# Softmax row factors of an attention kernel moved to the merge stage, and gate rows queued ahead of output weights

## The chip, the cores and the metric

The kernel runs on one core of a Trainium2 chip. The metric is the device time of one execution in microseconds (us), the median of several runs. Five engines work side by side: TensorE (PE, with its weight loads shown apart as PEld), VectorE (DVE), ScalarE (ACT), GpSimd (POOL) and SyncE (SP, which here only issues transfers). Transfers are carried by 16 DMA engines; SP and POOL each have a queue of them.

## What is computed

One layer over 2048 tokens of width 1024. One projection of the input feeds three branches: trailing-window pooling (A), causal attention with a forget-gate bias, 8 heads of 64 (B), and a state-space layer (C). Each branch is multiplied by the SiLU of its own gate path, lifted to width 1024, weighted by sigmoid gates, summed, projected and normalised.

```python
def one_block(args):
    ...
    logits = jnp.where(mask[None, None], scores + bias, -jnp.inf)
    p = jax.nn.softmax(logits, axis=-1)
    return jnp.einsum('bhqk,bkhd->bqhd', p, v.astype(jnp.float32))
...
y_b = fox_attention(zq..., zk..., zv..., zf) * jax.nn.silu(gbf)
...
merged = (gates[:, :, 0] * jnp.einsum('bsc,cd->bsd', y_a, w_up_a.astype(jnp.float32))
          + gates[:, :, 1] * jnp.einsum('bsc,cd->bsd', y_b, w_up_b.astype(jnp.float32))
          + gates[:, :, 2] * jnp.einsum('bsc,cd->bsd', y_c, w_up_c.astype(jnp.float32)))
out = jnp.einsum('bsd,de->bse', merged, w_out.astype(jnp.float32))
return layer_norm((DEEPNORM_ALPHA * x.astype(jnp.float32) + out).astype(x.dtype), ln_g, ln_b)
```

The division of the softmax by its row sum can be done at any point before the lift, since it is one factor per token and head.

## The kernel before

Everything is fp32; each operand of a product is split into a high and a low part, and three (in places two) TensorE passes stand for one fp32 product. There are three stages, each a block of five instruction streams that wait for one another only through semaphores; between two stages all engines meet.

**Stage 1** (`stage_project`) makes the branches A and C and the q, k, v rows, and writes them to DRAM scratch: `qkvT`, `silT` (SiLU gates, by channel and token) and `mixT` (branch outputs, by channel and token).

**Stage 2** (`stage_attend`) runs the 8 heads one after the other: four in a loop, three in a second loop, the last one written out. A head has 16 query tiles t of 128 tokens. Per tile PE makes scores (`queries`, L1468), DVE adds the bias and takes the row maximum (`logits`), ACT takes the exponential and its row sum (L1345), PE transposes the result in pieces of up to 512 keys (`turn`, L1491), and ACT and DVE copy the pieces to SBUF as `pt_hi` and `pt_lo`. Tiles go in pairs p = 0 to 7: after two tiles PE multiplies them by v (`values`, L1495, matmuls L1505 into `o_ps`), and then turns the reciprocal row sums of the pair into a row repeated over 64 partitions, by two transposes against the identity (L1510, one for each tile):

```python
last = pe.transpose(o_ps[0:HD, 1, a * P:(a + 1) * P],
                    row_inv[:, 2 * p + a:2 * p + a + 1].broadcast_to([P, HD]), ident[:])
```

ACT copies the lower half of `o_ps` (`low_rows`, L1313), DVE adds it (L1398) and multiplies by the repeated factors (L1400), and POOL stores the 64 x 256 result to `mixT` (`store_y`, L1262). POOL also fetches the next head's q, k, v. Between these steps PE works off the projection of the 24 gate tiles (`fill`, L1532), whose results go to `gateT`; how many of these matmuls stand in which gap is set by `fill_plan`. SP issues the gate tiles' weights and stores, and, near the end of the last head, what the merge stage needs first: three tiles of `w_up` (L1212), the first block's `mix` and `sil` rows (L1235), gate row 0 (L1237) and one half of `w_out` (L1226).

**Stage 3** (`stage_merge`) goes through 8 blocks of 256 tokens: the first, a loop of six, the last. Per block, `split_y` (L1595) multiplies `mix` by `sil` on DVE (L1604), ACT copies the product to `y_hi` (L1728), DVE makes `y_lo` (L1599). PE lifts in 8 steps d of 24 matmuls (L1886; two buffers, so that step d waits until DVE has weighted step d - 2). DVE multiplies each step by its three gate rows (L1815; `gate` has a ring of 4 buffers, one d each), sums them (L1823, L1827) and splits the sum (L1769, `m_split`). PE then projects by `w_out` (L1898 to L1913) for the two halves m of the block, and DVE and POOL finish the layer norm (`residual` L1776, `moments`, `normalise` L1805, POOL L1935 and L1937). In the first block the weights `w_up` and `w_out` are split by ACT and DVE as well. SP issues the loads of the stage in the order of its program: its queue is served in the order of issue, and its waits stand in the same stream (`m_split` before each `load_gate`, L1696).

## Time and profile before

| | us |
|---|---|
| median of 3 runs | 1944.86 |
| lowest and highest | 1942.52 and 1945.1 |
| the profiled execution | 1945.62 |
| its span, first to last instruction | 1944.1 |
| PE busy | 1915.4 (99%) |
| DVE, ACT, POOL busy | 1120.2 (58%), 708.7 (36%), 437.5 (23%) |

The profiled execution is 0.76 us above the median, and 1.5 us of it lie outside the span. Stage 1 takes the first 600 us, stage 2 ends near 1566 us, stage 3 takes the rest. A busy PE is not yet a PE at its peak: matmuls overlap, and the distance from start to start says what one costs.

### The profile page before, as it was taken

The numbers are of one execution on the slowest core, as the hardware profiler recorded it, in microseconds if no ns is written. First come the engines' busy times: TensorE is split into PE (matmuls) and PEld (weight loads), VectorE is DVE, ScalarE is ACT, GpSimd is POOL, SyncE is SP. The second block draws the span as 40 slices with busy tenths as digits, with TensorE's granted clock in tenths as the row PEclk, the third lists the DMA queues.
The fourth block names the chain that finished last, engine by engine and source line by source line (L and its number), as shares of the span: only waits on it lengthen the run. The fifth ranks groups of instructions, "written<-read, shape, count | busy, mean of one in ns | idle before, by whom it ended". The sixth has DMA issues, their size and how long they took to land. (4 is left out here: it accounts for less than half of the span.)

```text
span 1944.1 us, 30604 instructions
## 1 busy us (share of the span) xinstructions
PE 1915.4 (99%) x10596; PEld 1624.4 (84%) x10596; DVE 1120.2 (58%) x2144; ACT 708.7 (36%) x1091; POOL 437.5 (23%) x557
## 2 busy tenths in 40 slices
PE   8999999999999999999999999999999989999998
PEld 7887887888887888888888788888888878999997
DVE  5553226654245656656565665564645578777776
ACT  3111103111124555555555655554555541111110
POOL 2939910597000000000000000000000002222322
PEclk9999999999999999999999999999999999999999
DMA  7232326222522151331423415233142286556542
GB/s 193 69 96 87 108 96 197 64 97 108 151 100 93 50 140 59 86 107 49 135 67 98 164 49 145 64 88 105 49 128 66 92 259 217 165 173 171 172 119 87
DMA packets 105722, 221.73 MB, mean 114 GB/s; under 512 B 11016, under 2 KB 56760, under 8 KB 102040
## 3 DMA queue, kind: packets, MB, share of 16 engines
q1 hardware_dynamic: 92480, 164.56, 27.2%
q0 software_dynamic: 12592, 55.19, 10.4%
q10 hardware_dynamic: 576, 1.05, 0.1%
q8 instruction: 39, 0.64, 0.1%
q14 instruction: 35, 0.29, 0.1%
HBM read 155.09 MB, written 65.08 MB: 113 GB/s over the span
## 5 line engine op out<-in xcount | busy, mean ns | idle before, releaser
L1532 PE MATMUL g_ps<-x_hi,w_lo 128*128 128x512 f32 x768 | 309.3, 403 | 0.0
L1532 PE MATMUL g_ps<-x_hi,w_hi 128*128 128x512 f32 x768 | 307.7, 401 | 0.0
L1446 DVE TENSOR_TENSOR pt_lo<-t_ps,pt_hi 128x512 fp32r<-128x512 f32 (+2 forms) x320 | 192.1, 608 | 134.5 <-ACT pt_hi L1354 133.0
L1532 PE MATMUL g_ps<-x_lo,w_hi 128*128 128x512 f32 x768 | 228.0, 411 | 2.4 <-PEq L1568 1.2
L744 PE MATMUL tile_ps<-x_hi,w_hi 128*128 128x512 f32 x720 | 223.7, 392 | 0.0
L744 PE MATMUL tile_ps<-x_lo,w_hi 128*128 128x512 f32 x720 | 221.8, 389 | 0.0
L744 PE MATMUL tile_ps<-x_hi,w_lo 128*128 128x512 f32 x720 | 221.7, 389 | 0.0
L1354 ACT ACTIVATE pt_hi<-t_ps 128x512 fp32r<-128x512 f32 (+2 forms) x320 | 170.7, 534 | 134.5 <-PE t_ps L1491 130.1
L1262 POOL DMA_DIRECT2D mixT<-y_out x63 | 33.8, 536 | 746.8 <-DVE y_out L1400 746.8
L1386 DVE CUSTOM_DVE_ANT_0 s_sb<-s_ps,f_row 128x512 f32<-128x512 f32 (+2 forms) x320 | 180.5, 605 | 19.4 <-PE s_ps L1480 18.0
L1491 PE MATMUL t_ps<-ident,s_sb 128*128 128x128 f32 x1088 | 171.7, 273 | 0.6 <-DVE pt_lo L1446 0.6
L1532 PEld LDWEIGHTS g_ps<-x_hi,w_lo 128*128 128x128 f32 x768 | 145.4, 189 | 25.2
L1532 PEld LDWEIGHTS g_ps<-x_hi,w_hi 128*128 128x128 f32 x768 | 145.3, 189 | 25.0
L304 ACT ACTIVATE w_hi<-w_lo_raw 128x1024 fp32r<-128x1024 f32 x47 | 49.8, 1060 | 314.3 <-DMA w_lo_raw<-in_w_tiles 314.3
L1491 PEld LDWEIGHTS t_ps<-ident,s_sb 128*128 128x128 f32 x1088 | 133.6, 140 | 35.1 <-DVE pt_lo L1446 3.2
L744 PEld LDWEIGHTS tile_ps<-x_hi,w_hi 128*128 128x128 f32 x720 | 134.6, 188 | 29.3 <-issue 1.4
L744 PEld LDWEIGHTS tile_ps<-x_lo,w_hi 128*128 128x128 f32 x720 | 135.1, 188 | 28.2
L744 PEld LDWEIGHTS tile_ps<-x_hi,w_lo 128*128 128x128 f32 x720 | 135.1, 188 | 28.1
L1532 PEld LDWEIGHTS g_ps<-x_lo,w_hi 128*128 128x128 f32 x768 | 135.7, 190 | 26.1 <-DVE x_lo L1422 2.7
L1345 ACT ACTIVATE s_sb<-s_sb,neg_max 128x128 f32<-128x128 f32 (+15 forms) x128 | 153.4, 1198 | 9.0 <-DVE neg_max L1390 8.8
L1886 PE MATMUL u_ps<-y_hi,wu_hi 128*128 128x256 f32 x512 | 145.4, 284 | 10.3 <-DVE gate L1815 8.6
L1886 PE MATMUL u_ps<-y_lo,wu_hi 128*128 128x256 f32 x512 | 145.3, 284 | 0.0
(309 smaller groups left out, 3601.5 us busy)
## 6 DMA issues: line engine op xcount, KB each, us to landing
w_lo_raw<-in_w_tiles SPq DMA_DIRECT2D x95, 512.0 KB, 3.7
gateT<-g_out SPq DMA_DIRECT2D x96, 256.0 KB, 3.0
gate<-gateT SPq DMA_DIRECT2D x64, 384.0 KB, 4.6
qkvT<-zout SPq DMA_DIRECT2D x24, 512.0 KB, 3.4
x_lo_raw<-in_xT SPq DMA_DIRECT2D x20, 512.0 KB, 9.0
silT<-zout SPq DMA_DIRECT2D x16, 512.0 KB, 2.6
k_ll<-qkvT POOLq DMA_DIRECT2D x16, 512.0 KB, 7.1
q_st<-qkvT POOLq DMA_DIRECT2D x16, 512.0 KB, 9.2
```

The lines of the kernel that those rows point to most:

```text
L304: act.activation(w_hi[par][:], w_raw[par][:], ACT.Copy).then_inc(w_split_hi, 1)
L744: last = pe.matmul(tile_ps[par][:, c * BANK:(c + 1) * BANK], w[par][:, k, :], x[:, k, c * BANK:(c + 1) * BANK], start=(k == 0 and j == 0), ...
L1262: pool.dma_start(scr["mixT"][bass.ds(row, HD), p * 2 * P:(p + 1) * 2 * P], y_out[p % 2][:]).then_inc(y_stored, 16)
L1345: act.activation(row, row, ACT.Exp, bias=neg_max[t % 2][:], accum_out=row_sum[:, t:t + 1]).then_inc(p_ready, 1)
L1354: act.activation(pt_hi[:, k0 // P:(k0 + keys) // P, (t % 2) * P:(t % 2 + 1) * P], t_ps[n % 2][:, 0:keys].rearrange("p (k q) -> p k q", q=P ...
L1386: dve.tensor_tensor_reduce(s_sb[t % 2][:, k0:k0 + keys], s_ps[n % 3][:, 0:keys], f_row[:, k0:k0 + keys], 1.0, -3e38, ALU.subtract, ALU.max ...
L1446: dve.tensor_tensor(pt_lo[part], t_ps[n % 2][:, 0:keys].rearrange("p (k q) -> p k q", q=P), pt_hi[part].bitcast(F32), ALU.subtract).then_i ...
L1491: last = pe.transpose(t_ps[n % 2][:, a * P:(a + 1) * P], s_sb[t % 2][:, k0 + a * P:k0 + (a + 1) * P], ident[:])
L1532: mm = pe.matmul(g_ps[c][:], w[j % 2][:, k, :], x[:, k, c * BANK:(c + 1) * BANK], start=(r == 0), stop=(r == 3 * KT - 1))
L1886: mm = pe.matmul(u_ps[d % 2][:, n, :], w, y[:, k, :], start=(k == k0 and j == 0), stop=(k == k1 - 1 and j == 2))
```

## The change

In stage 2 the two transposes of each pair go, and so does DVE's product. `o_ps` goes to `mixT` without its factor. Once per head (for the last head twice: after pair 0 for tiles 0 and 1, and after pair 7) PE transposes the 128 x 16 table of reciprocals to 16 x 128, DVE copies it to SBUF (`inv_row`, 16 partitions), and one transfer writes each of its 16 rows 64 times into a new DRAM scratch `invT` (by channel of the head and token, like `mixT`), in runs of 512 bytes. POOL issues it; for the last head's tiles 2 to 15 SP does, at the head of stage 3. In stage 3 `invT` is read back, 2 x 256 KB per block, into `y_lo`, which is free between a block's lift and the next split, and DVE multiplies the `sil` rows of branch B by it (two more products per block). From the second block on `split_y` takes its groups in another order and the lift waits for all four. The last step of `normalise` moves from DVE to ACT. Two more `w_up` tiles (`late_raw`, in the place of `k_hh`) are loaded before stage 3 begins. In the first block SP issues the gate rows first, the second half of `w_out` in four pieces behind gate rows 4 to 7, and the mix rows of block 1 as soon as row 4 has been used.

```diff
-                pe.wait_ge(inv_ready, at(8, p + 1))
-                pe.sem_inc(passed)
-                for a in range(2):
-                    last = pe.transpose(o_ps[0:HD, 1, a * P:(a + 1) * P],
-                                        row_inv[:, 2 * p + a:2 * p + a + 1].broadcast_to([P, HD]), ident[:])
-                last.then_inc(o_full, 1)
+                if p == 7 or (final and p == 0):
+                    pe.wait_ge(inv_ready, at(1, 2 if final and p else 1))
+                    pe.sem_inc(passed)
+                    mm = pe.transpose(o_ps[0:Q_TILES, 1, 0:P], row_inv[:, 0:Q_TILES], ident[:])
+                mm.then_inc(o_full, 1)
...
-                dve.tensor_tensor(y[:], o_ps[0:HD, 0, :], o_low[:], ALU.add).then_inc(o_sum, 1)
-                dve.wait_ge(o_sum, at(8, p + 1))
-                dve.tensor_tensor(y[:], y[:], o_ps[0:HD, 1, :], ALU.mult).then_inc(y_ready, 1)
+                dve.wait_ge(y_free, at(9, p + (2 if last and p >= 3 else 1)))
+                dve.sem_inc(passed)
+                dve.tensor_tensor(y_out[p % 2], o_ps[0:HD, 0, :], o_low[:], ALU.add).then_inc(y_ready, 1)
+                if last and p == 0:
+                    dve.wait_ge(y_free, at(9, 2))
+                if p == 7 or (last and p == 0):
+                    dve.tensor_copy(inv_row, o_ps[0:Q_TILES, 1, 0:P]).then_inc(y_ready, 1)
...
+            def store_inv(h9, row, tiles, n):
+                pool.wait_ge(y_ready, h9 + n)
+                pool.dma_start(spread(scr, row, 0, tiles), over_rows(inv_row[0:tiles])).then_inc(y_stored, 16)
+                stored(h9 * 16 + 16 * n)
...
+    def scale(g):
+        dve.wait_ge(kept.mix_loaded[1], b * 64 + 64)
+        if g != 1:
+            dve.wait_ge(kept.mix_loaded[g], b * 32 + 32)
+        dve.tensor_tensor(kept.sil[g][:], kept.sil[g][:], group(kept.y_lo, g).bitcast(F32),
+                          ALU.mult).then_inc(kept.scaled, 1)
...
-            load_wu(EARLY)
-            for d in range(1, RING):
-                load_gate(0, d)
-                load_wu(EARLY + d)
-            load_wu(EARLY + RING)
-            load_wo(sp, kept, io["w_out"], 1)
+            load_gate(0, 1)
+            load_gate(0, 2)
+            load_wu(EARLY + LATE)
+            load_gate(0, 3)
+            for i in range(EARLY + LATE + 1, KT):
+                load_wu(i)
+            last_head = slice((HEADS - 1) * HD + 2 * P, HEADS * HD + 2 * P)
+            sp.dma_start(scr["mixT"][last_head, 14 * P:], kept.y_out[1][0:HD]).then_inc(kept.last_y_stored, 16)
+            sp.dma_start(spread(scr, (HEADS - 1) * HD, 2, Q_TILES - 2), over_rows(kept.y_out[0][HD + 2:HD + Q_TILES, 0:P])
+                         ).then_inc(kept.last_y_stored, 16)
             for c in range(NCH):
                 sp.wait_ge(kept.g_stored[c], 16 * (2 * T_GATE + 1))
-            sp.wait_ge(kept.last_y_stored, 16)
+            sp.wait_ge(kept.last_y_stored, 32)
...
                 for d in range(KT):
+                    if d == KT - 2 and not last:
+                        sp.wait_ge(lifted, b * KT + KT)
+                        load_inv(sp, kept, scr, b + 1)
                     sp.wait_ge(m_split, b * KT + (d + 1))
+                    if first and d == RING:
+                        load_mix(1)
                     if d + RING < KT:
                         load_gate(b, d + RING)
+                        if first:
+                            load_wo(sp, kept, io["w_out"], 1, (d,))
                     elif not last:
                         load_gate(b + 1, d + RING - KT)
-                if first:
-                    load_mix(1)
...
+            def normalise(b, m):
+                act.wait_ge(h_rstd, b * 10 + (5 * m + 5))
+                act.activation(x_t[m][:], x_t[m][:], ACT.Identity, scale=rstd[m][:], bias=fix[m][:]).then_inc(h_norm, 1)
```

How the instructions stand on three engines. First PE at the end of `values` for a late pair and the start of the next `turn` (`s_sb_99` is one of the two score buffers), before:

```order
L1505 MATMUL o_ps<-pt_hi,v_st 128x128
L1505 MATMUL o_ps<-pt_lo,v_st 128x128
L1507 REGISTER_ALU
L1510 MATMUL o_ps<-ident,row_inv 64x128 x2
L1485 REGISTER_ALU
L1489 REGISTER_ALU
L1491 MATMUL t_ps<-ident,s_sb_99 128x128 x4
```

and now:

```order
L1533 MATMUL o_ps<-pt_hi,v_st 128x128
L1533 MATMUL o_ps<-pt_lo,v_st 128x128
L1513 REGISTER_ALU
L1517 REGISTER_ALU
L1519 MATMUL t_ps<-ident,s_sb_99 128x128 x4
```

The two transposes and a register step of the wait before them are gone; the transposes of the scores follow the products directly.

Next SP at the head of stage 3 (`g_out_106` and `y_out_107`, `y_out_108` are store buffers, `gate_111` is ring place 0, so rows 4 and 0), before:

```order
L1681 DMA gateT<-g_out_106 128x512
L1678 DMA wu_lo_raw<-in_w_up 128x1024
L1674 DMA gate<-gateT 128x3x256
L1678 DMA wu_lo_raw<-in_w_up 128x1024
L1674 DMA gate<-gateT 128x3x256
L1678 DMA wu_lo_raw<-in_w_up 128x1024
L1674 DMA gate<-gateT 128x3x256
L1678 DMA wu_lo_raw<-in_w_up 128x1024 x2
L1587 DMA wo_raw<-in_w_out 128x2x512 x4
L1674 DMA gate_111<-gateT 128x3x256
```

and now:

```order
L1767 DMA gateT<-g_out_106 128x512
L1760 DMA gate<-gateT 128x3x256 x2
L1764 DMA wu_lo_raw<-in_w_up 128x1024
L1760 DMA gate<-gateT 128x3x256
L1764 DMA wu_lo_raw<-in_w_up 128x1024 x2
L1775 DMA mixT<-y_out_108 64x256
L1776 DMA invT<-y_out_107 14x64x128
L1760 DMA gate_111<-gateT 128x3x256
L1614 DMA wo_raw<-in_w_out 128x2x512
L1760 DMA gate<-gateT 128x3x256
L1614 DMA wo_raw<-in_w_out 128x2x512
```

Four pieces of `w_out` and two of `w_up` no longer stand ahead of gate row 4; a store of 14 x 64 rows does, and SP's wait for it.

Last DVE's `split_y` in a block of the loop (mix_87 to mix_90 and sil_91 to sil_94 are groups 0 to 3), before:

```order
L1604 TENSOR_TENSOR mix_87<-mix_87,sil_91 128x512
L1604 TENSOR_TENSOR mix_88<-mix_88,sil_92 128x512
L1599 TENSOR_TENSOR y_lo<-mix_87,y_hi 128x512
L1604 TENSOR_TENSOR mix_89<-mix_89,sil_93 128x512
L1599 TENSOR_TENSOR y_lo<-mix_88,y_hi 128x512
L1604 TENSOR_TENSOR mix_90<-mix_90,sil_94 128x512
L1599 TENSOR_TENSOR y_lo<-mix_89,y_hi 128x512
L1599 TENSOR_TENSOR y_lo<-mix_90,y_hi 128x512
L1776 SCALAR_TENSOR_TENSOR x_t_100<-x_t_100,h_ps 128x1024
```

and now:

```order
L1661 TENSOR_TENSOR mix_87<-mix_87,sil_91 128x512
L1661 TENSOR_TENSOR mix_90<-mix_90,sil_94 128x512
L1665 TENSOR_TENSOR y_lo<-mix_87,y_hi 128x512
L1665 TENSOR_TENSOR y_lo<-mix_90,y_hi 128x512
L1653 TENSOR_TENSOR sil_92<-sil_92,y_lo 128x512
L1653 TENSOR_TENSOR sil_93<-sil_93,y_lo 128x512
L1661 TENSOR_TENSOR mix_88<-mix_88,sil_92 128x512
L1661 TENSOR_TENSOR mix_89<-mix_89,sil_93 128x512
L1665 TENSOR_TENSOR y_lo<-mix_88,y_hi 128x512
L1665 TENSOR_TENSOR y_lo<-mix_89,y_hi 128x512
L1879 SCALAR_TENSOR_TENSOR x_t_100<-x_t_100,h_ps 128x1024
```

Ten operations stand where eight stood, the groups without a factor first, and the two that wait for `invT` behind them.

## Rows read from the trace of the kernel before

**Rows 1.** Page, part 1: busy us, share of the span, instructions.

```profile
PE 1915.4 (99%) x10596; PEld 1624.4 (84%) x10596; DVE 1120.2 (58%) x2144; ACT 708.7 (36%) x1091; POOL 437.5 (23%) x557
```

**Rows 2.** Groups by form: count, busy us, mean ns of one, idle before.

```profile
L1604 DVE TENSOR_TENSOR mix<-mix,sil 128x512 f32<-128x512 f32 x32 | 21.4, 686 | 5.7 <-DMA sil<-silT 5.6
L1510 PE MATMUL o_ps<-ident,row_inv 128*64 128x128 f32 x128 | 24.5, 272 | 0.0
```

**Rows 3.** Timeline of PE, end of a pair: start us, duration us, what.

```profile
1008.46 0.28 PE L1505 MATMUL o_ps<-pt_lo,v_st 128*128 128x128 f32 x1
1008.58 0.38 PE L1510 MATMUL o_ps<-ident,row_inv 128*64 128x128 f32 x2
1008.80 0.60 PE L1491 MATMUL t_ps<-ident,s_sb 128*128 128x128 f32 x4
```

**Rows 4.** Timeline of PE's weight loads at the same place.

```profile
1008.54 0.15 PEld L1510 LDWEIGHTS o_ps<-ident,row_inv 128*64 128x64 f32 x2
1008.69 0.47 PEld L1491 LDWEIGHTS t_ps<-ident,s_sb 128*128 128x128 f32 x4
```

**Rows 5.** Chain that ended last, third block of stage 3: start us, us, what.

```profile
1668.26 22.82 PE u_ps L1886 x192
...
1712.86 22.82 PE u_ps L1886 x192
```

**Rows 6.** Timeline of PE, first block of stage 3: in brackets idle before and releaser.

```profile
1566.76 0.36 PE L1886 MATMUL u_ps<-y_hi,wu_hi 128*128 128x256 f32 x1 [1.64 <-PEq L1121]
...
1592.09 0.55 PE L1886 MATMUL u_ps<-y_hi,wu_hi 128*128 128x256 f32 x1 [4.82 <-DVE gate L1815]
```

**Rows 7.** Chain that ended last, first block of stage 3.

```profile
1578.15 12.75 DMA gate<-gateT
```

**Rows 8.** Timeline of DVE, first block: gate rows 4 and 7.

```profile
1590.99 0.95 DVE L1815 SCALAR_TENSOR_TENSOR gate<-gate,u_ps 128x768 f32<-128x768 f32 x1 [4.70 <-DMA gate<-gateT]
...
1600.42 0.94 DVE L1815 SCALAR_TENSOR_TENSOR gate<-gate,u_ps 128x768 f32<-128x768 f32 x1
```

**Rows 9.** Windows: us, busy PE PEld DVE ACT POOL, PEclk, DMA share, GB/s.

```profile
1566.76:1588.76 22.00, 17.85 (x144) 17.29 (x144) 13.81 (x20) 7.58 (x10) 0.00 (x0) 1.00 0.98 332
1594.00:1596.00 2.00, 2.00 (x11) 2.00 (x11) 1.97 (x5) 1.42 (x2) 0.00 (x0) 0.50 0.74 155
1600.00:1610.00 10.00, 10.00 (x46) 8.24 (x46) 9.61 (x12) 4.03 (x5) 2.20 (x4) 1.00 0.91 290
42.00:44.00 2.00, 2.00 (x11) 1.65 (x10) 1.83 (x11) 0.00 (x0) 0.67 (x3) 1.00 1.22 105
```

**Rows 10.** DMA issues: count, KB each, median us from issue to landing.

```profile
gate<-gateT SPq DMA_DIRECT2D x64, 384.0 KB, 4.6
mix<-mixT SPq DMA_DIRECT2D x32, 256.0 KB, 4.5
mixT<-y_out POOLq DMA_DIRECT2D x63, 64.0 KB, 2.0
```

**Rows 11.** Timeline of DVE, end of stage 2.

```profile
1564.93 0.41 DVE L1400 TENSOR_TENSOR y_out<-y_out,o_ps 64x256 f32<-64x256 f32 x1
```

**Rows 12.** Timeline of DVE: last stores of a head, split and port waits of stage 3.

```profile
719.14 0.42 DVE L1398 TENSOR_TENSOR y_out<-o_ps,o_low 64x256 f32<-64x256 f32 x1
...
748.78 0.42 DVE L1398 TENSOR_TENSOR y_out<-o_ps,o_low 64x256 f32<-64x256 f32 x1 [1.79 <-ACT o_low L1313]
...
1628.49 2.50 DVE L1827 TENSOR_TENSOR gate<-gate 128x256 f32<-128x256 f32 x1
...
1672.21 0.43 DVE L1823 TENSOR_TENSOR gate<-gate 128x256 f32<-128x256 f32 x1
...
1703.33 1.22 DVE L1776 SCALAR_TENSOR_TENSOR x_t<-x_t,h_ps 128x1024 f32<-128x1024 f32 x1
```

**Rows 13.** Timeline of POOL, stage 3.

```profile
1628.25 2.46 POOL L1937 TENSOR_TENSOR x_t<-x_t,ln_b 128x1024 f32<-128x1024 f32 x1
...
1710.89 2.40 POOL L1937 TENSOR_TENSOR x_t<-x_t,ln_b 128x1024 f32<-128x1024 f32 x1
```

More of the change, by code:

```diff
@@ L1237, in _ @@
                         sp.dma_start(kept.gate0[:], gates[0][:, :, 0:BLOCK]).then_inc(kept.gate0_loaded, 16)
+                        for i in range(LATE):
+                            sp.dma_start(kept.late_raw[:, i].rearrange("p k c -> p (k c)"), io["w_up"][EARLY + i]
+                                         ).then_inc(kept.late_loaded, 16)
                     if phase == 0:
@@ L1438, in body @@
                     if t % 2 == 0 and t >= 2:
-                        output(at, t // 2 - 1)
-                    if t % 2 == 1:
+                        output(at, t // 2 - 1, last)
+                    if t == Q_TILES - 1 or (last and t == 1):
                         dve.wait_ge(p_ready, at(Q_TILES, t + 1))
-                        dve.reciprocal(row_inv[:, t - 1:t + 1], row_sum[:, t - 1:t + 1]).then_inc(inv_ready, 1)
+                        dve.reciprocal(row_inv[:, 0:t + 1], row_sum[:, 0:t + 1]).then_inc(inv_ready, 1)
                     for n, k0, keys in pieces(t):
@@ L1579, with load_wo @@
 BRANCH_K = ((0, 2), (2, 6), (6, 8))
-def load_wo(eng, kept, w_out, half):
+def load_wo(eng, kept, w_out, half, pairs=range(KT // 2)):
     cols = slice(half * BANK, (half + 1) * BANK)
-    for k in range(0, KT, 2):
+    for k in (2 * p for p in pairs):
         eng.dma_start(kept.wo_raw[:, k:k + 2, cols], w_out[:, k:k + 2, cols]).then_inc(kept.wo_loaded[k // 2], 16)
@@ L1725, in high_y @@
             def high_y(b):
-                for g in range(YG):
-                    act.wait_ge(prod, b * YG + (g + 1))
+                for n, g in enumerate(Y_ORDER):
+                    act.wait_ge(prod, b * YG + (n + 1))
                     act.activation(group(y_hi, g), mix[g][:], ACT.Copy).then_inc(y_high, 1)
@@ L1737, in body @@
                         root(b - 1, 1)
+                    if not first and d == 5:
+                        normalise(b - 1, 1)
                     act.wait_ge(merged, b * KT + (d + 1))
@@ L1881, in body @@
                         for k in range(k0, k1):
-                            if d == 0 and k % (KT // YG) == 0:
-                                pe.wait_ge(y_split, b * YG + (k // (KT // YG) + 1))
+                            if d == 0 and k % (KT // YG) == 0 and (first or k == 0):
+                                pe.wait_ge(y_split, b * YG + (k // (KT // YG) + 1 if first else YG))
                             hi, lo = wu_hi[:, KT - 1 - d, k, :], wu_lo[d][:, k, :]
```

173 lines of the change are left out of this document (113 added, 60 removed).

## The prediction

> **What bounds the kernel now.** I read the page's busy times first: PE is busy for 99% of the span, no other engine for more than 58% [rows 1]. Work taken from DVE, ACT or POOL is therefore worth nothing by itself; what counts is PE work that goes, and the few places where PE stands still. Next I took the groups by form for the operation that goes [rows 2], and the timeline of PE where it stands [rows 3], because a matmul's listed duration is not what it costs: the starts lie closer together than the durations. Then the waits: in stage 2 PE hardly waits, at the head of stage 3 it does. The chain and the timelines show for what: gate row 4, issued at 1578.15, lands 12.75 us later [rows 7], DVE has stood 4.70 us for it [rows 8], PE 4.82 us for DVE [rows 6], and PE then runs at a granted clock of 0.50, the lower of its two levels, 1.2 GHz [rows 9]. The first two blocks take 1668.26 - 1566.76 = 101.5 us [rows 5, 6], where a block in the steady state takes 1712.86 - 1668.26 = 44.6 [rows 5]: 12.3 us are lost there. In the steady blocks PE works without a gap.
>
> **The transposes.** 128 go and 9 new ones come (one per head, two in the last). In 55 pairs both go, in 9 one stays. Their listed mean is 272 ns [rows 2], but by starts the two cost 1008.80 - 1008.58 = 0.22 us together [rows 3]: the next matmul then follows the products after the 0.12 us after which the transpose followed them. The lower bound comes from the weight loads: the load for the next transpose can move up from 1008.69 to 1008.54 at best [rows 4], 0.15 us. I take 0.20, nearer to the starts, since the new load is one of 128 columns: 55 x 0.20 + 9 x 0.10 = 11.9 us less. Bounds: 55 x 0.15 + 9 x 0.07 = 8.9, and 55 x 0.22 + 9 x 0.11 = 13.1. All of it is on the path, as PE has nothing else to wait for there. The wait for the reciprocals goes too and was free.
>
> The listed duration is a rival by itself. The Trainium skill (TensorE: Matmul & The Clock Gate, Part 4: PE-mode transpose) gives a transpose about 275 ns inside a kernel, mostly access latency. The listed mean agrees; if each one removed gave that back, the sum would be 119 x 0.272 = 32.4 us. The starts speak against it.
>
> **What stage 2 gets.** DVE loses a product of 0.41 us per pair [rows 11] and gains 9 copies of a smaller tile; ACT gets `o_ps` 0.2 us earlier. Neither is the bound, so zero; if their cover were gone, they would only be better off. POOL gains 8 stores of up to 512 KB. They stand behind `store_y` of pair 7, and DVE needs their buffer place back only for pair 1 of the next head: 748.78 - 719.14 = 29.6 us later [rows 12]. The nearest row for their speed is that of other 512-byte runs in 16 partitions, 105 GB/s [rows 9]: 0.52 MB take 5.0 us, plus 2.0 us to landing as for the small stores [rows 10]. Hidden, by over 20 us.
>
> **The step from stage 2 to stage 3.** In the last head DVE's first `split_y` has two operations more, 0.6 us each by their distance (0.686 listed [rows 2]); instead of a product of 0.41 us ending at 1565.34 [rows 11] comes a small copy, 0.2 to 0.4. DVE ends about 1.0 us later, and PE waits 1.64 us at this step for the engines to meet [rows 6]. SP no longer ends the stage with a store. Cost between 0 and 1.0; I take +0.5.
>
> **The first block.** Times are from PE's start, 1566.76. DVE could use gate row 4 after five lift steps, 5 x 22.82 / 8 = 14.3 [rows 5]; it got it at 1590.99, at 24.2 [rows 8]. Ahead of row 4 now stand, on SP's queue: two `w_up` tiles issued before the stage but not through (1.0 MB; the queue before had just run dry), a gate store (0.25), three gate rows (1.125), three tiles (1.5), the y store (0.06): 3.94 MB of 2^20, 4.13 MB decimal, at 332 GB/s [rows 9] 12.4 us. Behind them the store of `invT`, 448 KB or 0.46 MB at 105 GB/s [rows 9]: 4.4. SP waits for its landing, 2.0 [rows 10], and only then issues row 4, 4.6 to landing [rows 10]. Sum 23.4. So what the pieces of `w_out` free is taken by the store and its wait: row 4 is 0.8 us earlier, no more. Bounds: the store at the full 332 GB/s takes 1.4, and row 4 comes at 20.4; at twice my price it comes at 27.8. From row 4 on DVE paces the lift at (1600.42 - 1590.99) / 3 = 3.14 us a step [rows 8], which nothing changes. Gain 0.8, between 3.8 and a loss of 3.6. At the early end PE's gap falls by as much, to about 1 us, and the clock may not drop; with 4 us at the lower level giving back 2, that end is 5.8.
>
> **The second block.** Its lift now waits for all of `split_y`, which waits for `invT`, two transfers issued after the lift of the first block. From 18.8 on the DMA engines have to move four gate rows (1.5), `w_out` (2.0), mix and sil (2.0), two gate rows (0.75), `invT` (0.5) and on POOL's queue x and the norm's vectors (2.0): 8.75 MB, 9.17 decimal. At 332 GB/s that ends at 46.4, at the 290 GB/s of the stretch where mix and x were moved before [rows 9] at 50.4. With 2.0 to land and seven steps of 0.6 on DVE `split_y` ends at 52.6 or 56.6; PE is ready at 55.0 - 0.8 = 54.2 (the first block took 101.5 - 46.5). So the wait is 0 to 2.4 us, and the layer norm queued behind `split_y` on DVE keeps the second block's old loss of 1.9. I take +1.5.
>
> **The steady blocks: zero.** `split_y` ended at 1703.33 [rows 12], the next lift began at 1712.86 [rows 5]. Ten operations for eight add 1.2 us. `invT` is issued after the lift's end, 1668.26 + 22.82 = 1691.1 [rows 5], at most 4.9 later where POOL's two operations of 2.46 hold DVE's sums [rows 13], and lands by 1700.5 with the 4.5 us of mix [rows 10], when DVE has done the groups without a factor. Some 7 us are left. The last step of the norm on ACT is off the path; a table load there would be hidden as well.
>
> **Sum.** -11.9 + 0.5 - 0.8 + 1.5 = -10.7. Against the profiled execution, 1945.62, that is 1934.9; this execution lay 0.76 above the median, so I forecast 1934.
>
> **Rivals.** *Row 4 in time.* The store runs at full speed or the queue ahead is shorter than I count: the first block gives back 5.8, the second waits for nothing: -11.9 + 0.5 - 5.8 - 0.5 = -17.7, about 1927. For it: 332 GB/s was a mean, and half of this traffic are large runs. Against it: 16 partitions and 512-byte runs gave 105 [rows 9].
>
> *DVE and POOL collide in every block.* In the second block a sum on DVE, both inputs in SBUF, took 2.50 us [rows 12] instead of 0.43, and ended with an operation on POOL [rows 13]. POOL's work for the first half of a block now come 1.8 us later (1.2 for two operations, the rest for ACT's slower step and the hand-over), so they end at 1713.3 + 1.8 = 1715.1 [rows 13]; the next block's first sum stands 1672.21 - 1668.26 = 3.95 us behind its start [rows 5, 12], at 1716.8. The margin is 1.7 us. If `invT` lands later than I count by that much, each of six blocks may pay the 1.9 us of the second one: 1934 + 11.4 = 1945, no change. The Trainium skill (SBUF — State Buffer, Who interferes with whom) has it as a lock: a DVE instruction with two SBUF inputs and a GpSimd instruction that reads SBUF exclude each other for the whole instruction. By that rule the trace agrees, 2.50 us beside POOL's 2.46.
>
> *Slower: a store that blocks DVE.* If a head's store of `invT` took over 29 us, DVE would stand at pair 1 of the next head with the copies of the scores queued behind it, and PE behind those. At 32 us, six times my price, 7 heads lose 3 us or more each, and the stores at the stage's head some 20: 1934 + 41 = 1975. Only a store from 16 partitions that is served one partition at a time would do that.
>
> *Listed duration counts:* 1934 - 20.5 = 1913.5.
>
> **Chances.** Forecast 0.56, its own range 1929 to 1939 (transposes 8.9 to 13.1, head of stage 3 about 3 either way). Row 4 in time 0.26. Collision 0.10. Slower 0.05. Listed duration 0.03. The range of 8 in 10 runs from 1925, below row 4 in time with 13.1 for the transposes, to 1941, where the forecast's bad bounds add up; it leaves out most of the last three, 0.16. A measurement of this kernel can tell about 0.2%, 3.9 us, from no change. Faster, below 1941, are the first two, the last and 0.02 of the collision: 0.87. Same: the rest of the collision, 0.08. Slower: 0.05.
>
> **What the profile would show.** Right: `o_ps<-ident,row_inv` 9 times; stage 2 shorter by 9 to 13 us with PE without new waits; the store of `invT` at 4 to 7 us; DVE still waiting for gate row 4 by 4 us or more; the clock at 0.50 once in the first block. Wrong: no wait for row 4 (the store was cheap); a wait of PE on `y_lo` in the loop; DVE sums of 2.5 us at the first steps of a block; DVE waiting on a store in stage 2.

## The result, and the profile after

| us | before | after |
|---|---|---|
| median of 5 runs | 1944.86 | 1933.83 |
| lowest and highest | 1942.52 and 1947.82 | 1932.45 and 1935.04 |
| span of the profiled execution | 1944.1 | 1932.3 |

The ratio is 0.9942, 95% interval 0.9931 to 0.9953: 11.0 us less, where 1934.0 was forecast. The sum was nearly exact, but in the two profiles two of its terms were not, and their errors nearly cancelled.

The page, part 1 (busy us, share of the span, instructions), beside [rows 1], and the groups of the transpose that stays and of the split's product, beside [rows 2] (count, minimum, median and maximum in ns for the first; busy us and mean ns for the second):

```profile
PE 1904.5 (99%) x10477; PEld 1613.7 (84%) x10477; DVE 1094.0 (57%) x2050; ACT 724.7 (38%) x1106; POOL 443.7 (23%) x565
```

```profile
L1538 PE MATMUL o_ps<-ident,row_inv x9: 276/276/277, 716.1 to 1549.6; 128*16 128x128 f32 x9
```

```profile
L1661 DVE TENSOR_TENSOR mix<-mix,sil 128x512 f32<-128x512 f32 x32 | 20.8, 685 | 2.3 <-DMA sil<-silT 2.3
```

PE has 119 matmuls fewer, and 9 transposes of the factors are left. The timeline of PE after (start us, duration us, in brackets the idle time before and its releaser): the start of stage 2, its largest new wait, the start of stage 3, and the waits and the block starts behind it.

```profile
601.24 2.10 PE L1559 MATMUL g_ps<-x_lo,w_hi 128*128 128x512 f32 x8 [1.16 <-PEq L1595]
...
690.04 0.66 PE L1519 MATMUL t_ps<-ident,s_sb 128*128 128x128 f32 x4 [1.89 <-DVE pt_lo L1474]
...
1557.19 0.35 PE L1990 MATMUL u_ps<-y_hi,wu_hi 128*128 128x256 f32 x1 [1.88 <-PEq L1127]
...
1579.79 0.55 PE L1990 MATMUL u_ps<-y_hi,wu_hi 128*128 128x256 f32 x1 [4.29 <-DVE gate L1919]
...
1609.59 0.28 PE L1990 MATMUL u_ps<-y_hi,wu_hi 128*128 128x256 f32 x1
...
1620.10 0.39 PE L1990 MATMUL u_ps<-y_hi,wu_hi 128*128 128x256 f32 x1 [1.83 <-DVE gate L1919]
...
1656.30 0.28 PE L1990 MATMUL u_ps<-y_hi,wu_hi 128*128 128x256 f32 x1
```

The same view of the kernel before, start of stage 2 and of the second block of stage 3:

```profile
601.43 2.10 PE L1532 MATMUL g_ps<-x_lo,w_hi 128*128 128x512 f32 x8 [1.16 <-PEq L1568]
...
1621.74 0.28 PE L1886 MATMUL u_ps<-y_hi,wu_hi 128*128 128x256 f32 x1
...
1668.09 0.28 PE L1886 MATMUL u_ps<-y_hi,wu_hi 128*128 128x256 f32 x1
```

From these starts the difference of the two spans, 11.8 us, comes apart (stage 1 gives the missing 0.2):

| stretch, us | before | after | difference | forecast |
|---|---|---|---|---|
| stage 2 with the step to stage 3 | 1566.76 - 601.43 = 965.33 | 1557.19 - 601.24 = 955.95 | -9.4 | -11.4 |
| first block | 54.98 | 52.40 | -2.6 | -0.8 |
| second block | 46.35 | 46.71 | +0.4 | +1.5 |
| from the third block to the end | 1944.1 - 1668.09 = 276.0 | 1932.3 - 1656.30 = 276.0 | 0 | 0 |

The chain that ended last, after (start us, us, what), beside [rows 5, 7]:

```profile
1562.70 10.73 DMA invT<-y_out
...
1575.08 7.36 DMA gate<-gateT
...
1590.14 3.29 SPq L1638
...
1593.47 10.86 DMA y_lo<-invT
...
1656.46 22.82 PE u_ps L1990 x192
1679.29 21.78 PE h_ps L2017 x96
1701.07 22.82 PE u_ps L1990 x192
```

The head of stage 3 now hangs on transfers: the last head's store of `invT`, the gate rows behind it, then the reading of `invT`. The third block is 44.61 us long, as before. DVE's timeline after, gate row 4, two of its sums in the second block, then the end of the next split, beside [rows 8, 12]:

```profile
1578.69 0.95 DVE L1919 SCALAR_TENSOR_TENSOR gate<-gate,u_ps 128x768 f32<-128x768 f32 x1 [4.17 <-DMA gate<-gateT]
...
1614.78 1.89 DVE L1927 TENSOR_TENSOR gate<-gate 128x256 f32<-128x256 f32 x1
1616.70 2.48 DVE L1931 TENSOR_TENSOR gate<-gate 128x256 f32<-128x256 f32 x1
...
1645.26 1.29 DVE L1653 TENSOR_TENSOR sil<-sil,y_lo 128x512 f32<-128x512 f32 x2 [1.95 <-DMA y_lo<-invT]
...
1647.85 1.30 DVE L1665 TENSOR_TENSOR y_lo<-mix,y_hi 128x512 fp32r<-128x512 f32 x2
```

Windows after (us, then busy us of PE, PEld, DVE, ACT, POOL, the granted clock, DMA share, GB/s), beside [rows 9]:

```profile
1567.00:1570.00 3.00, 2.94 (x25) 2.77 (x24) 2.97 (x6) 1.37 (x2) 0.00 (x0) 1.00 0.92 305
1570.00:1573.50 3.50, 3.47 (x29) 3.29 (x29) 3.47 (x7) 1.45 (x3) 0.00 (x0) 1.00 0.30 93
...
1580.00:1582.00 2.00, 2.00 (x10) 2.00 (x11) 1.91 (x4) 1.20 (x2) 0.00 (x0) 0.50 0.98 333
...
1588.00:1600.00 12.00, 12.00 (x53) 9.67 (x52) 10.59 (x13) 5.05 (x7) 2.20 (x4) 1.00 1.06 386
```

The loads ahead of the store end at about 1570; what is left of it trickles at 93 GB/s until 1573.4.

### The profile page after: what moved, and what is told of

The parts are those of the page before. It is cut to its first block and busy times, and to the rows that moved or that the text cites. A ratio compares the mean times of both kernels' runs of the same rounds, so it can differ in the third digit from the quotient of the medians.

```text
span 1932.3 us, 30301 instructions
## 1 busy us (share of the span) xinstructions
PE 1904.5 (99%) x10477; PEld 1613.7 (84%) x10477; DVE 1094.0 (57%) x2050; ACT 724.7 (38%) x1106; POOL 443.7 (23%) x565
```

## The experiments

Theory: PE's work that goes is worth its distance from start to start; the head of stage 3 is set by what stands ahead of gate row 4 in SP's stream, the landing of the `invT` store above all. Rivals: the listed duration counts; the order of the issues is worth little, because the same bytes are moved; the store disturbs more than it shows. Ratios are to the kernel before as it ran beside each (its medians lie between 1944.29 and 1944.88), with their 95% intervals.

**The first block: what holds gate row 4**

`inv_wait`: the wait for the store's landing goes behind gate row 4.

```diff
-            sp.wait_ge(kept.last_y_stored, 32)
             def body(b, first, last):
...
                     if first and d == RING:
+                        sp.wait_ge(kept.last_y_stored, 32)
                         load_mix(1)
```

> Changed kernel, but SP waits for the landing of the last y store and of the last head's invT store only ahead of the mix rows of block 1, no longer ahead of gate row 4; the store still stands ahead of row 4 in the queue. Theory (the wait for the landing holds row 4 back): row 4 is issued some 6 us after PE's start of the stage instead of 16.4, lands at 15 to 18 instead of 21.5, PE's stop of 4.29 us shrinks to 0 to 1 and the granted clock stays at 1.00 in the first block; first block 46 to 48.5 us instead of 52.4, total 1928 to 1930. Rival A (the 16-partition store fills the queue, so that what stands behind it lands late with or without the wait): row 4 still lands at 20 or later, first block over 51, total 1932 to 1934. Rival B (what the first block gives back, the second loses, because invT and the mix rows of block 1 arrive no earlier): first block under 49, but PE then waits 3 to 5 us for y_lo at the start of the second block; total 1932 to 1934.

Measured: 1929.98 us, 0.9926 (0.9912 to 0.9939), as the theory had it. `inv_behind` in addition issues the store behind row 4:

```diff
-            sp.dma_start(spread(scr, (HEADS - 1) * HD, 2, Q_TILES - 2), ...
...
                         load_gate(b, d + RING)
+                        if first and d == 0:
+                            sp.dma_start(spread(scr, (HEADS - 1) * HD, 2, Q_TILES - 2), ...
```

> As the kernel with the later wait, but the last head's invT store is also issued behind gate row 4 instead of ahead of it. Theory (only the wait for the landing matters, the place in the queue little): within 1 us of that kernel; row 4 lands 1 to 3 us earlier still, which is of no use once it lands before DVE has done four steps, at 17.3 us. Rival A (the store's place in the queue is what holds row 4 back): this kernel gains 3 to 6 us over the one with the later wait alone. Total 1927 to 1930 in either case. If the store, now later, delays the mix rows of block 1, PE waits for y_lo at the second block and the total is 1931 to 1934.

Measured: 1928.58 us, 0.9922 (0.9908 to 0.9935). Timeline of DVE in `inv_wait`, gate row 4:

```profile
1576.45 0.95 DVE L1919 SCALAR_TENSOR_TENSOR gate<-gate,u_ps 128x768 f32<-128x768 f32 x1 [2.74 <-DMA gate<-gateT]
```

and in `inv_behind`, gate row 5:

```profile
1577.13 0.95 DVE L1921 SCALAR_TENSOR_TENSOR gate<-gate,u_ps 128x768 f32<-128x768 f32 x1 [2.40 <-DMA gate<-gateT]
```

Without the wait row 4 came 18.3 us after PE's start at 1558.19 instead of 21.5, just outside the 15 to 18 expected, and PE's stop fell from 4.29 to 2.03, not to 1. Behind row 4 the store no longer delays that row (PE's start 1555.16; DVE used row 4 at 16.4, without a wait), but row 5 is the late one. So both count, the wait and the place in the queue; the totals cannot be told apart. The first blocks take 48.43 and 48.99 us, against 52.40.

`wo_first`: the pieces of `w_out` ahead of the store and of row 4.

```diff
+            load_wo(sp, kept, io["w_out"], 1)
             last_head = slice((HEADS - 1) * HD + 2 * P, HEADS * HD + 2 * P)
...
-                        if first:
-                            load_wo(sp, kept, io["w_out"], 1, (d,))
```

> Changed kernel, but the four pieces of the second half of w_out are issued before gate row 4 and before the invT store, as the kernel before had them. Theory (row 4 comes when the queue ahead has been moved): 2.1 MB more at 305 to 332 GB/s are 6.3 to 6.9 us, row 4 lands at 28 instead of 21.5, PE's stop grows from 4.3 to about 10.5; the rest of the first block no longer shares the DMA engines with w_out, which gives some of it back. Total 1938 to 1941. Rival (the order of the issues hardly matters, as the same bytes are to be moved before the first block ends): within 2 us of the changed kernel, 1932 to 1936.

Measured: 1938.82 us, 0.9967 (0.9955 to 0.9978), inside the theory's range. PE's timeline shows the stop that was expected:

```profile
1585.93 0.55 PE L1989 MATMUL u_ps<-y_hi,wu_hi 128*128 128x256 f32 x1 [10.01 <-DVE gate L1918]
```

The place of the pieces of `w_out` is worth 5.0 us within the changed kernel (1938.82 - 1933.83). `before_order` makes the whole reordering of SP's issues alone, in the kernel before:

```diff
-            load_wu(EARLY)
-            for d in range(1, RING):
-                load_gate(0, d)
-                load_wu(EARLY + d)
-            load_wu(EARLY + RING)
-            load_wo(sp, kept, io["w_out"], 1)
+            load_gate(0, 1)
+            load_gate(0, 2)
+            load_wu(EARLY)
+            load_gate(0, 3)
+            for i in range(EARLY + 1, KT):
+                load_wu(i)
...
+                    if first and d == RING:
+                        load_mix(1)
...
+                        if first:
+                            load_wo(sp, kept, io["w_out"], 1, (d,))
```

> Kernel before with the order of SP's issues at the head of the merge stage alone: gate rows 1 to 3 ahead of the w_up tiles, the second half of w_out in four pieces behind gate rows 4 to 7, the mix rows of block 1 as soon as row 4 has been used. No invT, transposes and products as before. Theory: with no store of invT to wait for, row 4 lands 14 to 17 us after PE's start instead of 24.2, PE's stops of 2.45 and 4.82 us go, the clock stays at 1.00; the first block takes 46 to 49 us instead of 55.0; total 1936 to 1939, that is 6 to 9 us less. It would show that the reordering alone is worth more than the 2.2 us that the first two blocks gained in the changed kernel, and that the invT store took the rest. Rival (DVE's pace of 3.14 us a step and the loading of w_out set the first block anyway): 0 to 3 us less, 1942 to 1945.

Measured: 1940.67 us, 0.9982 (0.9973 to 0.9991): 4 us less, short of the 6 to 9 expected. ACT's and PE's timelines say why:

```profile
1578.79 1.06 ACT L1721 ACTIVATE wu_hi<-wu_lo_raw 128x1024 fp32r<-128x1024 f32 x1 [9.69 <-DMA wu_lo_raw<-in_w_up]
```

```profile
1582.11 0.55 PE L1888 MATMUL u_ps<-y_hi,wu_hi 128*128 128x256 f32 x1 [5.15 <-DVE gate L1817]
```

With the gate rows first, the tile of `w_up` for the fourth lift step is late; DVE, which splits it between two steps, stands, and PE stops 5.15 us. The two tiles loaded before the stage remove this in the changed kernel. `late_after` takes them back:

```diff
-                        for i in range(LATE):
-                            sp.dma_start(kept.late_raw[:, i].rearrange("p k c -> p (k c)"), io["w_up"][EARLY + i]
...
             load_gate(0, 2)
+            for i in range(LATE):
+                sp.dma_start(kept.late_raw[:, i].rearrange("p k c -> p (k c)"), io["w_up"][EARLY + i]
```

> Changed kernel, but the two tiles of w_up that it loads before the merge stage begins (late_raw) are issued at the head of the stage instead, behind gate rows 1 and 2. Theory (the reordering of the gate rows pays only because these two tiles are there already; in the kernel before with the reordering alone DVE and PE stood 5 us for such a tile): DVE stands for tile 3 from about 5 to 11 us after PE's start, PE stops 4 to 6 us at its fourth lift step; part of PE's stop for gate row 4 goes in return, as DVE is late for it: total 2 to 5 us more than the changed kernel, 1936 to 1939. Rival (the bytes ahead of row 4 are the same, so only row 4 counts): within 1.5 us, 1932 to 1935.

Measured: 1935.31 us, 0.9947 (0.9933 to 0.996). The total, 1.5 us more than the changed kernel, lies between the ranges of theory and rival and does not decide. The trace shows the theory's stop:

```profile
1570.67 0.55 PE L1990 MATMUL u_ps<-y_hi,wu_hi 128*128 128x256 f32 x1 [6.32 <-DVE gate L1919]
```

and the first two blocks take 102.63 us where 99.11 stood, 3.5 more; this execution's stage 2 was 1.7 us shorter than that of the changed kernel.

**The price of a transpose.** `trans_back` puts two unused transposes behind the products of each of the 55 pairs, `trans_twice` four (with `(0, 1, 0, 1)` for `range(2)`); both show in full what is added:

```diff
+                else:
+                    for a in range(2):
+                        mm = pe.transpose(o_ps[0:HD, 1, a * P:(a + 1) * P],
+                                          ident[:, 2 * p + a:2 * p + a + 1].broadcast_to([P, HD]), ident[:])
```

> Changed kernel with two transposes put back behind the products of each pair that has none now (55 pairs, 110 transposes, of columns of the identity, into the place where the repeated factors stood); nothing reads them. Theory (a transpose costs the distance of its start to the next, 0.10 to 0.11 us): 11 to 12 us more than the changed kernel, 1944 to 1947, hence as long as the kernel before or a little longer. Rival (its listed duration of 0.272 us counts): 30 us more, about 1964. Rival (PE's time was covered by waits for DVE anyway): 0 to 3 us more.

Measured: 1941.70 us, 0.998 (0.9971 to 0.9989): 7.9 more than the changed kernel, between theory and the rival of no cost; the listed duration (30 us) is out. Yet PE's timeline has them at the same distance as before, 0.22 us for two, beside [rows 3]:

```profile
1008.14 0.28 PE L1533 MATMUL o_ps<-pt_lo,v_st 128*128 128x128 f32 x1
1008.26 0.38 PE L1541 MATMUL o_ps<-ident 128*64 128x128 f32 x2
1008.48 0.60 PE L1519 MATMUL t_ps<-ident,s_sb 128*128 128x128 f32 x4
```

> Changed kernel with four unused transposes behind the products of each of the 55 pairs, twice as many as in the kernel with two, which took 7.9 us more than the changed kernel, 0.07 us each, where the starts in its trace stand 0.11 us apart. Theory (each costs 0.10 to 0.11 us; the first two seemed cheaper because with them PE no longer waits 1.9 us for gate weights in the first head and 0.15 us for DVE at each head's start): the next 110 cost 11 to 12 us, total 1952.5 to 1954. Rival (each costs 0.07 us throughout, since its weight load of 64 columns is cheaper than that of 128): total 1949 to 1950.

Measured: 1953.30 us, 1.0043 (1.0029 to 1.0056), the theory's value. The second 110 cost 11.6 us, 0.105 each, what the starts say (12.2 if each kernel is set against the kernel before that ran beside it). The first 110 bring only 7.9. The traces show in part where the rest went.

First, PE waits elsewhere without them: it is idle for 7.40 us in stage 2 of the changed kernel, for 5.71 in that of `trans_back`. Most of the difference is the stop at 690.04, for gate weights that ACT gets late. ACT's timeline after (before, the same wait was 1.11):

```profile
687.72 1.06 ACT L1321 ACTIVATE w_hi<-w_lo_raw 128x1024 fp32r<-128x1024 f32 x1 [3.40 <-DMA w_lo_raw<-in_w_tiles]
```

This stop is 0.27 to 1.93 us in eight profiles without the pairs' transposes, and not above 0.28 in those with them (`trans_back`, `trans_twice`, the kernel before, `before_order`). PE's idle time in stage 2 is 5.9 to 7.7 us in the eight and 5.4 to 5.7 in the four.

Second, the clock. In each of these twelve profiles it falls to 0.50 once in the middle of stage 2, and it stays there longer in some executions than in others. Windows of the changed kernel, then of `trans_back`:

```profile
1076.00:1096.00 20.00, 19.10 (x82) 14.05 (x82) 14.01 (x29) 13.62 (x27) 0.80 (x1) 0.83 0.65 194
```

```profile
1076.00:1096.00 20.00, 18.79 (x84) 14.01 (x83) 15.10 (x28) 13.21 (x25) 1.35 (x2) 0.91 0.83 255
```

The mean clock of this stretch is 0.83 in six of the twelve and 0.91 in the other six, also where the code of the stage is the same; 20 x 0.08 is an estimate of 1.6 us. So stage 2 is compared here between profiles with the same clock:

| stage 2 with the step to stage 3, us | clock 0.91 | clock 0.83 |
|---|---|---|
| without the pairs' transposes | 953.91 to 955.29, mean 954.3 (`inv_wait`, `inv_behind`, `late_after`, `gates_first`) | 955.41 to 956.42, mean 955.9 (changed kernel, `norm_dve`, `residual_early`); 956.93 (`wo_first`, where the clock also fell at 691) |
| as in the kernel before | 965.33 (kernel before) | 967.08 (`before_order`) |
| two unused transposes a pair | 963.82 (`trans_back`) | |
| four unused transposes a pair | | 976.70 (`trans_twice`) |

Like with like, 110 transposes cost 9.5 us and 220 cost 20.8, and the change took 11.0 to 11.2 us out of stage 2. The clock of the executions without a profile is not known, so why the medians give 7.9 for the first 110 stays open in part.

**The cover of the `invT` stores.** `store3` and `store5` write the `invT` of each of the first seven heads three and five times (the edit with the numbers of `store3`):

```diff
                 pool.wait_ge(y_ready, h9 + n)
+                for r in range(2 if h is not None else 0):
+                    pool.dma_start(spread(scr, row, 0, tiles), over_rows(inv_row[0:tiles])).then_inc(again, 16)
+                    pool.wait_ge(again, h * 32 + 16 * (r + 1))
```

> Changed kernel, but POOL writes each of the first seven heads' invT three times, each time waiting for the landing. One store takes 7.4 to 8.8 us from issue to landing, DVE needs the place back 25.3 us after the first issue (723.55 to 748.9 in the first head). Theory (hidden until then): three stores end at 24 to 27 us, so 0 to 1.5 us a head, total 1933 to 1944. Rival (stores in stage 2 disturb the loads of the weights and the next head's rows on the same DMA engines): visible waits of ACT or PE for loads, 2 us a head or more, total over 1947.

> Changed kernel, but POOL writes each of the first seven heads' invT five times, each time waiting for the landing. Theory: five stores take 37 to 44 us where 25.3 are free; DVE stands 12 to 18 us a head at its second pair with the copies of the scores queued behind it, and PE behind those; 7 heads lose 80 to 125 us, and PE's clock falls to the lower level after each stop: total 2015 to 2065. Rival (PE has other work, the gate tiles, and is not stopped by DVE): under 30 us more, below 1964.

Measured: 1962.36 us, 1.0084 (1.0069 to 1.01), and 2063.56 us, 1.0605 (1.0589 to 1.0622). POOL's timeline in `store3`, first head (three stores, then the next head's first):

```profile
721.97 0.80 POOL L1287 DMA_DIRECT2D invT<-y_out  x1 [2.38 <-DMA mixT<-y_out]
730.61 0.79 POOL L1287 DMA_DIRECT2D invT<-y_out  x1 [7.84 <-DMA invT<-y_out]
740.08 0.77 POOL L1290 DMA_DIRECT2D invT<-y_out  x1 [8.68 <-DMA invT<-y_out]
749.54 0.56 POOL L1278 DMA_DIRECT2D mixT<-y_out  x1 [8.69 <-issue]
```

ACT's and PE's at the same time:

```profile
742.07 1.06 ACT L1325 ACTIVATE w_hi<-w_lo_raw 128x1024 fp32r<-128x1024 f32 x1 [4.59 <-DMA w_lo_raw<-in_w_tiles]
```

```profile
744.80 0.44 PE L1523 MATMUL t_ps<-ident,s_sb 128*128 128x128 f32 x2 [2.31 <-ACT s_sb L1374]
```

Three stores are not hidden, and it is the rival that holds: they end about when DVE needs the place back, but the gate weights beside them come late, ACT stands 4.59 us, PE 2.31, and the window behind shows the clock at the lower level:

```profile
748.00:750.00 2.00, 2.00 (x6) 1.57 (x5) 0.53 (x5) 0.00 (x0) 0.46 (x1) 0.50 0.04 13
```

That is 28.5 us more in seven heads, 4.1 a head: PE is idle for 27.0 us in stage 2 where 7.4 stood, and the rest fits the lower clock of the whole execution (0.989 against 0.996). Stops for late weights, 1.49 to 2.79 us, follow six of the seven heads; behind the last one DVE also waited 5.1 us for the place itself, and PE 5.97. With five DVE waits for the place itself, as the theory had it (waits of DVE and PE in the first head: us in total, times, longest):

```profile
DVE y_out L1428 <- POOLq L1273: 17.8, 1, 17.8
...
PE t_ps L1523 <- DVE pt_lo L1478: 13.6, 1, 13.6
```

**The second block.** `gates_first` takes `inv_behind` and puts row 5 ahead of the first piece of `w_out` and of the store too:

```diff
                         load_gate(b, d + RING)
-                        if first and d == 0:
+                        if first and d:
+                            load_wo(sp, kept, io["w_out"], 1, ((0,), (1,), (2, 3))[d - 1])
+                        if first and d == 1:
                             sp.dma_start(spread(scr, (HEADS - 1) * HD, 2, Q_TILES - 2), ...
```

> As the kernel with the invT store behind gate row 4, but gate row 5 also goes ahead of the first piece of w_out and of the store, row 6 ahead of the second piece, row 7 ahead of the last two. In that kernel row 5 came 22.0 us after PE's start, DVE stood 2.40 us and PE 2.55 us for it. Theory (what is queued ahead of each gate row sets the first block): row 5 lands by 19, PE's stop falls to 0 to 0.5, first block 46 to 47.5 us instead of 49.0; total 1926 to 1928. Rival (DVE or PE then stands for the pieces of w_out, which come later): PE waits at its first projection by w_out, first block 48.5 or more; total 1928 to 1930.

`residual_early` in addition moves one operation of DVE:

```diff
         finish(3)
+        if between:
+            between()
         scale(1)
...
-                    split_y(dve, kept, b + 1)
-                residual(b, 0)
+                    split_y(dve, kept, b + 1, between=(lambda: residual(b, 0)) if first else None)
+                if not first:
+                    residual(b, 0)
```

> As the kernel with gate rows ahead of the pieces of w_out, and in the first block DVE adds the residual of the first half while it waits for invT (1.35 us), ahead of the products with the row factors instead of behind the split. Theory (the second block loses its time to POOL's norm of the first half, which holds two of DVE's sums for 1.89 and 2.48 us instead of 0.42 just when PE needs them): the norm reaches POOL 1.2 us earlier, the sums lose 1.2 us less, PE's stop in the second block falls from 1.5 to 0.3; total 1 to 1.5 us below the kernel with the gate rows first, 1925 to 1927. Rival (the split of the second block's input is what comes late, and this delays it by 1.2): no change or 1 us more.

`norm_dve` gives the last step of the norm back to DVE:

```diff
-                dve.tensor_scalar(t, mean_var[m][:, 0:1], r, -1.0, ALU.mult, ALU.mult).then_inc(h_rstd, 1)
+                dve.sem_inc(h_rstd, 1)
+                dve.tensor_scalar(x_t[m][:], x_t[m][:], mean_var[m][:, 0:1], rstd[m][:], ALU.subtract, ALU.mult).then_inc(h_norm, 1)
```

> Changed kernel with the last step of the layer norm on DVE, as before the change. Theory (DVE and ACT are not the bound in the steady blocks, some 7 us are free): steady blocks stay at 44.61 us; DVE is 1.2 us later at the start of the second block, which costs 0 to 1.5; total 1933 to 1936. Rival (DVE's sums then run into POOL's work in every block): six blocks lose up to 1.9 us each, about 1945.

Measured: 1930.68 us, 0.9928 (0.9915 to 0.9942); 1930.14 us, 0.9922 (0.9908 to 0.9935); 1932.13 us, 0.9933 (0.9919 to 0.9946). `gates_first` has the expected first block (46.79 us, PE's stop 0.37), but its median is above the expected 1926 to 1928. Its five executions lie between 1926.57 and 1932.5, and the profiled one is the shortest, so no profile shows what the longer ones met. In the profiled one the second block grew to 47.27, PE stopping for the sums:

```profile
1612.82 0.39 PE L1992 MATMUL u_ps<-y_hi,wu_hi 128*128 128x256 f32 x1 [2.19 <-DVE gate L1921]
```

Set side by side, from the starts of the blocks on PE and the end of the split for the second block on DVE (its last `y_lo` operation), all in us from PE's start of the stage:

| kernel | split ends | second block starts | its length | third starts | third start less split end |
|---|---|---|---|---|---|
| gates_first | 46.00 | 46.79 | 47.27 | 94.06 | 48.06 |
| inv_wait | 46.20 | 48.43 | 45.83 | 94.26 | 48.06 |
| inv_behind | 47.28 | 48.99 | 46.35 | 95.34 | 48.06 |
| changed kernel | 51.06 | 52.40 | 46.71 | 99.11 | 48.05 |
| trans_back | 51.29 | 52.98 | 46.38 | 99.36 | 48.07 |
| late_after | 54.57 | 56.11 | 46.52 | 102.63 | 48.06 |
| wo_first | 55.11 | 57.96 | 45.22 | 103.18 | 48.07 |
| norm_dve | 51.12 | 52.48 | 46.13 | 98.61 | 47.49 |
| residual_early | 48.59 | 50.46 | 44.96 | 95.42 | 46.83 |
| kernel before | 53.95 | 54.98 | 46.35 | 101.33 | 47.38 |
| before_order | 46.54 | 52.91 | 44.60 | 97.51 | 50.97 |

In seven kernels with one order of DVE's work the third block starts 48.05 to 48.07 us after the end of the split, whatever the first block did; in `trans_twice`, `store3` and `store5`, which have the same order, it is 48.06 to 48.07. The layer norm of the first half stands behind the split on DVE and reaches POOL a fixed time later: POOL's first operation of it starts 5.74 us behind the end of the split in the changed kernel and in `gates_first`, 5.18 in `norm_dve`, 4.49 in `residual_early`. There it holds DVE's sums, and these hold PE: a first block that ends earlier only makes PE wait longer in the second. The residual ahead of the split's second half takes 1.23 us from the distance, as the theory said (1.2); the norm on DVE takes 0.57, since POOL then starts earlier: where up to 1.5 us of loss was expected of `norm_dve`, its second block is 0.6 shorter, its median, 1932.13, is below the expected 1933 to 1936, its steady blocks are 44.61 as before, and the rival is out. Only `before_order` escapes: its split ended 6.4 us ahead of PE, and its second block is a steady one. DVE's sums in `residual_early`, the first of them shorter than in the changed kernel:

```profile
1612.09 1.18 DVE L1931 TENSOR_TENSOR gate<-gate 128x256 f32<-128x256 f32 x1
...
1613.30 2.50 DVE L1935 TENSOR_TENSOR gate<-gate 128x256 f32<-128x256 f32 x1
```

Its total, expected at 1925 to 1927, shows no gain beside `gates_first` (0.5 us, within the scatter); in its profile PE stood 2.27 us for `w_out`, the clock was at 0.66 in the first 5 us of the stage, and the first block was 3.7 us longer. The split ended at 48.59 instead of 46.00, so the rival, a split that comes later by as much as the norm gains, fits the total as well.

The four versions with the later wait (`inv_wait`, `inv_behind`, `gates_first`, `residual_early`) lie within 2.1 us of one another, 3.15 to 5.25 below the changed kernel (2.6 to 5.0 if each is set against the kernel before that ran beside it). `inv_behind` has the lowest median, 1928.58; it beats the kernel before by 16 us.

## Why the prediction was right, and where it was not

**Transposes.** The price by starts was right: 0.105 us each for the second 110 against 0.10 taken and 0.11 by the starts, and the listed 0.272 us was not what one costs. By the figure of the Trainium skill (TensorE: Matmul & The Clock Gate, Part 4: PE-mode transpose), about 275 ns for a bf16 transpose in one kernel, an estimate of 119 x 0.275 = 32.7 us would have come back. The trace agrees with the figure as a duration (276 ns for the nine that stay), and the runs show that it is no price. The step that did not hold in full is "All of it is on the path, as PE has nothing else to wait for there". What is late next, the gate weights in the first head, was nowhere in the sum: PE's idle time in stage 2 rose from 5.42 to 7.40 us, and ACT's for gate weights from 63.9 to 71.4 us in 42 waits. Stage 2 in the two profiles became 9.4 shorter, not 11.4. But the clock in 1076 to 1096 was 0.91 before and 0.83 after, and profiles with the same clock give 11.0 to 11.2, so most of the missing 2.0 us need not be an error of the term. The medians leave less for stage 2, 11.0 us in all with the 2.2 of the first two blocks of the profiles in it; which of the two is right stays open.

**Step from stage 2 to stage 3.** PE's wait is 1.88 instead of 1.64 us, +0.24 where 0 to 1.0 stood. Right.

**First block.** The queue ahead of the store was right: 12.4 us predicted, the rate falls at 1570, 12.8 after PE's start. What was left of the store then moved at 93 GB/s in the mean of 3.5 us, near the 105 taken. The mis-sized term is 4.4 + 2.0 for the store behind that queue: it was through at 1573.43, 16.2 us, only 3.5 behind the queue. 93 GB/s for 3.5 us are 0.33 of its 0.46 MB, so at least 0.13 MB had gone beside the loads. Row 4 then took 5.1 from issue to use (4.6 predicted), 21.5 instead of 23.4. Gain 2.6 instead of 0.8, within the bounds of 3.8 and -3.6. DVE waited 4.17 us for row 4 and PE 4.29, and the clock went to 0.50 once, as said.

**Second block.** PE did not wait for the split: it ended at 51.06, below the 52.6 to 56.6 predicted, as row 4 came earlier and the transfers ran at 386 GB/s in 1588 to 1600, where 290 and 332 were taken. That the norm "keeps the second block's old loss of 1.9" was near the truth, but I counted it as fixed, and the table shows that it grows and shrinks with the distance between the split's end and PE. DVE's sums of 1.89 and 2.48 us lie beside POOL's two operations of the norm (timeline of POOL, after):

```profile
1613.99 2.38 POOL L2039 TENSOR_TENSOR x_t<-x_t,ln_g 128x1024 f32<-128x1024 f32 x1 [23.78 <-ACT x_t L1832]
1616.45 2.44 POOL L2041 TENSOR_TENSOR x_t<-x_t,ln_b 128x1024 f32<-128x1024 f32 x1
```

The Trainium skill (SBUF — State Buffer, Who interferes with whom) has it that such a pair, a DVE instruction with two SBUF inputs and a GpSimd instruction that reads SBUF, exclude each other for a whole instruction; the trace agrees, as each sum ends 0.3 us behind an operation on POOL.

**Steady blocks.** Zero, as predicted: the split ends at 1649.15 for a lift at 1656.30, 7.1 us ahead (some 7 were predicted), and PE has no wait in them. The rival of a collision in every block is out: from the third block on DVE's long sums stand only late in a lift (the first 21 us behind its start), and PE does not wait for them.

**The other rivals.** Row 4 in time did not happen, but `inv_behind` shows that it could: 5.3 us lay in the wait for the store and in its place. The store that blocks DVE did not happen either (DMA issues after, 715 to 740: KB, us to landing):

```profile
invT<-y_out POOLq DMA_DIRECT2D x1, 512.0 KB, 7.4
```

As the row shows, from issue to landing it takes 7.4 us in the first head; the median over the seven heads is 8.2, above the 4 to 7 that were predicted. DVE used the place again 25.3 us after the issue, less than the 29.6 taken from the trace of before, which counts from DVE's last operation of the head, some 4 us ahead of the issue. `store5` shows that mechanism, `store3` mostly another one in front of it, the weights that come late.

That the sum fits within 0.2 us of the median is luck: in the two profiles it has 2.0 too much in stage 2, for most of which the clock of the two executions can account, and 2.9 too little at the head of stage 3.

## What to carry to other kernels

Cost removed TensorE work by the distance of starts, and then ask which load or which engine PE will meet when it comes earlier: here PE's idle time in stage 2 rose by 2.0 of 11 us gained. Before two profiles of a stage are compared, compare the granted clock in it: here it differed by an estimate of 1.6 us for the same code. A store that must land before the next load is issued belongs behind the loads that something waits for, or its wait does. Where a block is shortened, look for the chain that sets the block behind it; here the end of the split set the third block's start to 0.02 us, and gains in the first block were handed back in the second.

## What was not expected of the hardware

- A transfer of 512 KB in 512-byte runs out of 16 partitions took 7.4 us to land in the first head, and while such stores ran one behind the other (`store3`) the load of 512 KB of gate weights kept ACT waiting 4.59 us.
- PE's stops of 2.03 and 2.55 us in the first block (`inv_wait`, `inv_behind`) left the granted clock at 1.00, those of 4.29 and 10.01 brought it to 0.50, the lower of the two levels. The length of the stop does not settle it: the stop near 690 left it at 1.00 with 1.89 us (changed kernel) and brought it to 0.50 in 691 to 694 with 1.93 (`wo_first`), and in the middle of stage 2 it falls in the twelve profiles soon behind 16 transposes of 64x64 and a stop of 0.86 us.
- The length of stage 2 differs by 3.0 us between executions whose code there is the same (953.9 to 956.9), which is more than most of the steps argued over, and the four longest are those with the clock at 0.83 in 1076 to 1096; the profile of one execution does not settle a step of 1 us, the fixed distances inside it do.
